# Eight conditioning pairs projected in the scan stage of a two-layer S5 / short-convolution trunk, and not in the stage that forms u

## The chip, the core and the metric

The kernel runs on one core of one Trainium2 chip. The figure that counts is the device time of one execution in microseconds (us). The engines named below are PE (TensorE, matmuls; PEld is its weight load), DVE (VectorE), ACT (ScalarE), POOL (GpSimd) and SP (SyncE, which here only issues DMAs). They run side by side and wait for each other by semaphores.

## What is computed

The reference is one inference step of two layers over 1,024 prompt tokens and 8 single-token samples, 1,024 features wide:

```python
mods = (silu(c) @ w_ada + b_ada).reshape(n, DEPTH, 2, 3, D)   # shift, scale, gate: the conditioning
# layer 0: S5 mixer
u = h @ w_in                        # h = x * (1 + scale) + shift
states = scan(a_bar, b_bar * u)     # complex, 64 groups x 64 states, over the 1,024 tokens
y = gelu(Re(c * states) + d * u);  z = y @ w_glu
m = z[:D] * sigmoid(z[D:]);  x = layer_norm(ALPHA * x + gate * m)
# then a ConvFFN, then layer 1: a gated short convolution and a ConvFFN
```

`w_ada` is 1024 x 12288. It is cut into 96 units of 128 output columns, and two units make a pair. Eight pairs are projected first of all, and the other 40 "later" pairs are spread over the stages up to the end of the scan. They hold modulations that are first read after the scan.

## The kernel before, in words

All large products are made of three matmuls on numbers that are split in a high and a low part (`WH`, `WL` from `RAW`; `HH`, `HL`). POOL splits each 128x1024 weight unit with two tensor_tensor instructions, both reading SBUF (L443 and L445 in `split_unit`).

A later pair a takes these steps. A 1 MB load fills one of two `ADA` buffers (L1028, issued by ACT). `ada_partial` is 8 matmuls on PE (L573). ACT's `take_partial` then issues the load of pair a+2 into the buffer that came free, and copies the partial sums to `EVA` (L1036). `ada_sum` is two small matmuls (L582). ACT's `take_mod` writes two `MOD` columns (L1043).

Three stages matter here.

**x stage.** h is formed while the first 4 later pairs are projected.

**u stage** (n = 0 to 7, PE loop at L653). One unit of u = h @ w_in in three thirds of 344 tokens (24 matmuls each, L593 to L595), three pairs between them, and at the end `s5_param(n)`: transposes (L634), the product k0 (L641) and two transposes (L647). DVE meanwhile forms the tables of group n in one fixed order in `s5_params`: the state input (L1538 to L1546), C times the powers of A in `PKA` (L1557 to L1566) and eight small copies that end in the signal `s_bd`, the rotation (L1583 to L1591), and last `KR` (L1596), which needs PE's k0. SP stores `PKA` to DRAM once `KR` is taken (L361), and DVE's L1557 of the next group waits until that store has landed (`s_pk`). PE waits for `KR` of the last group before the first pair of a step (`s_kr`), and for `s_bd` before k0. POOL splits one unit a step, released by the end of a step's third third (`s_up`).

**Scan stage** (j = 0 to 7, PE loop at L780). DVE turns, scans and turns back the states of eight groups of channels (`chunk_states`, `scans`, `sample_y`, `states_out`, `y_low`). PE makes the chunk inputs (L713), tokens and chunks (L691, L699), outputs (L751), the Toeplitz part (L724), sample inputs (L735, which wait for DVE's `sample_y`) and the way back (L766). Two pairs a step lie between them in steps 0 to 4, one in steps 5 and 6. ACT copies between PSUM and SBUF, and its fixed order puts `take_chunks` ahead of the second `take_mod`. SP loads the tables that were stored in the u stage.

The S5 scan is followed by the GLU and the rest of the network, 2.18 of the kernel's 2.55 milliseconds.

Of the kernel before, what the change touches and what calls it, by code (L numbers as in the profile page):

```python
# [48 lines left out]

ADA0 = 16  # L50
NG = (96 - ADA0) // 2
G_X, G_U = 4, 3
G_SCAN = (2, 2, 2, 2, 2, 1, 1)


U_S5, U_GLU, U_UP, U_SC = 8, 16, 4, 6
# [27 lines left out]
def trunk_kernel(nc, xT, cT, wada, bada, wstream, lam, bT, cS, dT, h0T, ident, stack, eye16, pmask, lnp,  # L84
                 cwf, cwc, stf, stc, yT, sfin, ssm, fb, fs1, cb, cs1):
    ctx = ExitStack()
    with ctx:
        def sem(name):
            return ctx.enter_context(nc.semaphore(name))
# [122 lines left out]
        BK = [ctx.enter_context(nc.psum_tensor(f"bank{i}", [128, 512], F32)) for i in range(8)]  # L212
# [17 lines left out]
        s_mod = sem("ada_pair_modulations_taken")  # L230
# [4 lines left out]
        s_up = sem("up_bank_done")  # L235
# [331 lines left out]
        def _(pe):  # L567
            def ada_partial(a, out):

                pe.wait_ge(s_adain[a % 2], 16 * (a // 2 + 1))  # L570
                for i in (0, 2, 4, 6, 1, 3, 5, 7):
                    g = i // 2
                    m = pe.matmul(out[32 * g:32 * (g + 1), :].rearrange("p (a n) -> p a n", a=2), SCP[:, i, :],  # L573
                                  ADA[:, a % 2, :, 128 * i:128 * (i + 1)],
                                  start=i % 2 == 0, stop=i % 2 == 1, skip_group_check=True)
                m.then_inc(s_ada, 1)

            def ada_sum(a, out):

                pe.wait_ge(s_apart, a + 1)  # L580
                for i in range(2):
                    m = pe.matmul(out[:, 9 * i:9 * (i + 1)], EVA[:, a % 2, 128 * i:128 * (i + 1)], STK[:, :],  # L582
                                  start=True, stop=True, skip_group_check=True)
                m.then_inc(s_asum, 1)

            def up_half(slot, t, k0):

                o = BK[3 * (slot % 2) + t][:, 0:TH]
                for k in range(k0, k0 + KC // 2):
                    wh = WH[:, slot, 128 * k:128 * (k + 1)]  # L590
                    wl = WL[:, slot, 128 * k:128 * (k + 1)]
                    hh, hl = HH[:, k, TH * t:TH * (t + 1)], HL[:, k, TH * t:TH * (t + 1)]
                    pe.matmul(o, wh, hh, start=k == 0, stop=False)  # L593
                    pe.matmul(o, wh, hl, start=False, stop=False)  # L594
                    m = pe.matmul(o, wl, hh, start=False, stop=k == KC - 1)  # L595
                return m
# [56 lines left out]
            for n in range(KC):  # L653
                a, slot = G_X + G_U * n, n % 2
                pe.wait_ge(s_unit, n + 1)
                if n >= 2:
                    pe.wait_ge(s_ev, 3 * n - 5)
                up_half(slot, 0, 0)
                up_half(slot, 0, 4).then_inc(s_up, 1)
                if n:  # L660
                    pe.wait_ge(s_bdtev, n)
                    pe.wait_ge(s_kr, n)
                ada_partial(a, BK[7][:, 0:256])
                if n >= 2:
                    pe.wait_ge(s_ev, 3 * n - 4)
                up_half(slot, 1, 0)
                ada_sum(a, BK[6][:, 0:18])
                ada_partial(a + 1, BK[7][:, 0:256])
                up_half(slot, 1, 4).then_inc(s_up, 1)
                pe.wait_ge(s_mod, a + 1)  # L670
                ada_sum(a + 1, BK[6][:, 0:18])
                ada_partial(a + 2, BK[7][:, 0:256])
                if n >= 2:
                    pe.wait_ge(s_ev, 3 * n - 3)
                up_half(slot, 2, 0)
                pe.wait_ge(s_mod, a + 2)
                ada_sum(a + 2, BK[6][:, 0:18])
                up_half(slot, 2, 4).then_inc(s_up, 1)
                pe.wait_ge(s_mod, a + 3)
                s5_param(n)  # L680

            def to_tokens(j):
# [11 lines left out]
            def to_chunks(j):  # L694

                pe.wait_ge(s_tokev, 2 * j + 2)
                for h in range(2):
                    for q in range(4):
                        m = pe.transpose(BK[4 + h][:, 128 * q:128 * (q + 1)],  # L699
                                         UTOK[:, 4 * h + q].rearrange("p s c -> p (s c)"), IDN[:, :])  # L700
                    m.then_inc(s_ut, 1)
# [53 lines left out]
            def back(j):  # L755

                pe.wait_ge(s_yt, 2 * (j + 1))
                if j + 2 < KC:
                    pe.wait_ge(s_utev, 2 * (j + 3))
                else:  # L760
                    pe.wait_ge(s_yf, j)
                for s in range(L):
                    for h in range(2):
                        rows = slice(64 * h, 64 * (h + 1))
                        out = BK[4 + h][:, :].rearrange("p (n s) -> p s n", s=L)[:, s, :]
                        m = pe.transpose(out, YT[rows, s, :], IDN[rows, rows])  # L766
                m.then_inc(s_yb, 1)
# [4 lines left out]
            a = G_X + G_U * KC  # L772
# [7 lines left out]
            for j in range(KC):  # L780
                n = G_SCAN[j] if j < KC - 1 else 0
                if j + 1 < KC:
                    chunk_inputs(j + 1)
                if n:
                    pe.wait_ge(s_mod, a)
                    ada_partial(a, BK[7][:, 0:256])
                if j + 2 < KC:
                    to_tokens(j + 2)
                if n:
                    ada_sum(a, BK[7][:, 256:274])  # L790
                outputs(j)
                if j + 2 < KC:
                    to_chunks(j + 2)
                if n > 1:
                    pe.wait_ge(s_mod, a + 1)
                    ada_partial(a + 1, BK[7][:, 0:256])
                if j + 1 < KC:
                    toeplitz(j + 1)
                if n > 1:
                    ada_sum(a + 1, BK[7][:, 256:274])  # L800
                if j + 1 < KC:
                    sample_inputs(j + 1)
                back(j)
                a += n


# [212 lines left out]
        def _(act):  # L1019
# [11 lines left out]
            def take_partial(a, part):  # L1031

                act.wait_ge(s_ada, a + 1)
                if a + 2 < NG:
                    load_pair(a + 2)
                act.activation(EVA[:, a % 2, :], part, ACT.Copy).then_inc(s_apart, 1)  # L1036

            def take_mod(a, sums):

                act.wait_ge(s_asum, a + 1)  # L1040
                for i in range(2):
                    u = ADA0 + 2 * a + i
                    m = act.activation(MOD[:, u, :], sums[:, 9 * i:9 * (i + 1)], ACT.Identity, bias=BADA[:, u:u + 1])  # L1043
                m.then_inc(s_mod, 1)
# [4 lines left out]
            for k in range(KC):  # L1049
# [5 lines left out]
                a = k - (KC - G_X)  # L1055
# [11 lines left out]
            def take_u(n):  # L1067

                a, part, sums = G_X + G_U * n, BK[7][:, 0:256], BK[6][:, 0:18]
                take_third(n, 0)  # L1070
                take_partial(a, part)
                take_mod(a, sums)
                take_partial(a + 1, part)
                take_third(n, 1)
                take_mod(a + 1, sums)
                take_partial(a + 2, part)
                take_mod(a + 2, sums)
                take_third(n, 2)

            def take_params(j):  # L1080
# [40 lines left out]
            def take_back(j):  # L1121

                act.wait_ge(s_ysd, j + 1)
                act.activation(UALL[:, j, SEQ:NT], SQ_[:, 6, 0:8], ACT.Gelu_apprx_tanh)
                act.wait_ge(s_yb, j + 1)
                for h in range(2):
                    m = act.activation(UALL[:, j, 512 * h:512 * (h + 1)], BK[4 + h][:, :], ACT.Copy)
                m.then_inc(s_yf, 1)
                act.drain()
                act.activation(HH[:, j, :], UALL[:, j, :], ACT.Copy).then_inc(s_hhy, 1)  # L1130
# [3 lines left out]
            a = G_X + G_U * KC  # L1134
            part, sums = BK[7][:, 0:256], BK[7][:, 256:274]
# [4 lines left out]
            for j in range(KC):  # L1140
                n = G_SCAN[j] if j < KC - 1 else 0
                if n:
                    take_partial(a, part)
                if j + 2 < KC:
                    take_tokens(j + 2)
                if n:
                    take_mod(a, sums)
                take_y(j)
                if n > 1:
                    take_partial(a + 1, part)  # L1150
                if j + 2 < KC:
                    take_chunks(j + 2)
                if n > 1:
                    take_mod(a + 1, sums)
                take_back(j)
                a += n


# [967 lines left out]
```

## Time and profile before

| | us |
|---|---|
| median of three runs | 2550.86 (2550.76 to 2556.8) |
| the profiled execution | 2549.89 |
| its span in the profile | 2548.1 |
| PE busy | 2412.0 (95%) |
| DVE busy | 1645.5 (65%) |
| ACT busy | 646.1 (25%) |
| POOL busy | 1000.7 (39%) |

The span is the time from the first to the last instruction on the core. A timeline row gives the start, the duration, the engine, the source line, what is written and read, and in brackets how long the engine was idle before it and what it waited for. The u stage runs from 72.3 to 234 us, the start of the scan stage from 234 to 247.9, and the scan stage from there to 357.7.

### The profile page before, as it was taken

What the parts mean: (1) busy time and instruction counts of PE and PEld (TensorE: products, weight loads), DVE (VectorE), ACT (ScalarE), POOL (GpSimd) and SP (SyncE); (2) the same over time, 40 slices, a digit from 0 to 9 for tenths busy, and PEclk for the clock granted to TensorE, in tenths of its full rate; (3) what the DMA queues carried; (4) which work ended last, traced back from release to release, by engine and by line L of the source; (5) the groups of instructions that cost most, each with busy time, mean ns of one, the idle gap of its engine ahead of it and who ended that gap; (6) DMA issues with size and microseconds to landing.
All of it is one profiled execution on the core that took longest, in us unless ns stands there. A gap on an engine that the chain in (4) does not pass through costs nothing.

```text
span 2548.1 us, 39720 instructions
## 1 busy us (share of the span) xinstructions
PE 2412.0 (95%) x16080; PEld 2301.3 (90%) x16080; DVE 1645.5 (65%) x2228; ACT 646.1 (25%) x1273; POOL 1000.7 (39%) x503
## 2 busy tenths in 40 slices
PE   5897979998999999999998999998899999999996
PEld 2686779988999999999997999997899999999994
DVE  7885963266566666677675643665667766666676
ACT  2222431144222222222124101115322222112223
POOL 3323004435434444444423734433734444444430
PEclk8898989999999999999999999999999999999998
DMA  8687851110111111111101211110111111111102
GB/s 312 231 295 255 303 192 68 43 42 22 45 50 50 50 50 44 48 49 43 50 34 24 74 47 53 42 42 17 58 51 43 49 50 42 50 43 46 45 26 75
DMA packets 79120, 200.98 MB, mean 79 GB/s; under 512 B 27376, under 2 KB 35312, under 8 KB 77808
## 3 DMA queue, kind: packets, MB, share of 16 engines
q1 hardware_dynamic: 62000, 155.83, 17.9%
q10 hardware_dynamic: 16960, 42.80, 4.8%
q8 instruction: 127, 2.08, 0.3%
q14 instruction: 33, 0.27, 0.0%
HBM read 177.47 MB, written 21.14 MB: 78 GB/s over the span
## 4 chain that ended last, share of the span: by engine, by line
PE 82%; DVE 7%; ACT 3%; DMA 2%; DVEq 2%; issue 1%; ACTq 0%; POOL 0%; SPq 0%; POOLq 0%
PE bank L593 18%; PE bank L595 18%; PE bank L594 17%; PE bank L830 8%; PE bank L832 7%; PE bank L831 7%; DMA ADA<-in_wada 2%; PE bank L819 1%; PE bank L821 1%; PE bank L820 1%; ACT XRAW L1215 1%; PE bank L573 1%; ACT HH L1225 1%; PE bank L872 1%; DVE TQ L1640 1%
## 5 line engine op out<-in xcount | busy, mean ns | idle before, releaser
L593 PE MATMUL bank<-HH,WH 128*128 128x344 f32 x2880 | 929.2, 323 | 17.1 <-ACT ROWS L1294 12.8
L443 POOL TENSOR_TENSOR WH<-RAW,ZERO 128x1024 fp32r<-128x1024 f32 x188 | 386.1, 2054 | 1413.7 <-PE bank L595 673.9
L594 PE MATMUL bank<-HL,WH 128*128 128x344 f32 x2880 | 923.1, 321 | 0.0
L595 PE MATMUL bank<-HH,WL 128*128 128x344 f32 x2880 | 923.0, 320 | 0.0
L593 PEld LDWEIGHTS bank<-HH,WH 128*128 128x128 f32 x2880 | 544.1, 189 | 28.1 <-issue 21.9
L594 PEld LDWEIGHTS bank<-HL,WH 128*128 128x128 f32 x2880 | 544.1, 189 | 0.0
L595 PEld LDWEIGHTS bank<-HH,WL 128*128 128x128 f32 x2880 | 544.1, 189 | 0.0
L445 POOL TENSOR_TENSOR WL<-RAW,WH 128x1024 fp32r<-128x1024 f32 x188 | 531.3, 2826 | 14.8
L1758 DVE SCALAR_TENSOR_TENSOR X<-bank,MOD,X 128x344 f32<-128x344 f32 (+1 forms) x480 | 274.2, 571 | 342.5 <-PE bank L832 240.6
L830 PE MATMUL bank<-GH,WH 128*128 128x344 f32 x1248 | 408.8, 328 | 5.4 <-DVE X L1782 5.4
L832 PE MATMUL bank<-GH,WL 128*128 128x344 f32 x1248 | 401.0, 321 | 0.0
L831 PE MATMUL bank<-GL,WH 128*128 128x344 f32 x1248 | 400.4, 321 | 0.0
L830 PEld LDWEIGHTS bank<-GH,WH 128*128 128x128 f32 x1248 | 235.2, 188 | 23.4 <-DVE X L1782 6.8
L831 PEld LDWEIGHTS bank<-GL,WH 128*128 128x128 f32 x1248 | 235.9, 189 | 0.9
L832 PEld LDWEIGHTS bank<-GH,WL 128*128 128x128 f32 x1248 | 235.7, 189 | 0.0
L1915 DVE SCALAR_TENSOR_TENSOR ROWS<-ROWS,CWF 128x1024 f32<-128x1024 f32 x88 | 185.3, 2106 | 61.0 <-ACT ROWS L1294 61.0
L1301 ACT ACTIVATE ROWS<-ROWS 128x1032 f32<-128x1032 f32 x44 | 47.1, 1070 | 625.7 <-DVE ROWS L1921 625.6
L1294 ACT ACTIVATE ROWS<-bank,CWF 128x344 f32<-128x344 f32 x264 | 174.9, 662 | 0.0
L1290 ACT ACTIVATE ROWS<-bank 128x344 f32<-128x344 f32 x264 | 124.3, 471 | 143.3 <-PE bank L595 128.5
L819 PE MATMUL bank<-HH,WH 128*128 128x344 f32 x384 | 128.5, 335 | 13.9 <-issue 8.7
L1920 DVE SCALAR_TENSOR_TENSOR ROWS<-STF,CWF,ROWS 128x8 f32<-128x8 f32 x88 | 128.1, 1456 | 14.2 <-issue 12.7
L1916 DVE SCALAR_TENSOR_TENSOR ROWS<-STF,CWF,ROWS 128x8 f32<-128x8 f32 x88 | 133.4, 1516 | 0.0
(301 smaller groups left out, 2360.0 us busy)
## 6 DMA issues: line engine op xcount, KB each, us to landing
RAW<-in_wstream SPq DMA_DIRECT2D x188, 512.0 KB, 3.2
ADA<-in_wada ACTq DMA_DIRECT2D x40, 1024.0 KB, 6.1
s_pack<-PKA SPq DMA_DIRECT2D x8, 1344.0 KB, 6.5
PKB<-s_pack SPq DMA_DIRECT2D x12, 512.0 KB, 5.6
PKB<-s_pack SPq DMA_DIRECT2D x8, 576.0 KB, 4.9
XRAW<-in_xT SPq DMA_DIRECT2D x8, 516.0 KB, 16.6
X<-in_xT SPq DMA_DIRECT2D x1, 4128.0 KB, 13.4
s_pack<-AW SPq DMA_DIRECT2D x8, 512.0 KB, 2.8
```

The costliest lines, as they stand in the source:

```text
L443: pool.tensor_tensor(WH[:, slot, :], RAW[:, slot % 2, :], bc(ZERO[:, :], [128, 1024]), ALU.add).then_inc(s_hi, 1)
L445: pool.tensor_tensor(WL[:, slot, :], RAW[:, slot % 2, :], WH[:, slot, :].bitcast(F32), ALU.subtract)\
L593: pe.matmul(o, wh, hh, start=k == 0, stop=False)
L594: pe.matmul(o, wh, hl, start=False, stop=False)
L595: m = pe.matmul(o, wl, hh, start=False, stop=k == KC - 1)
L819: pe.matmul(o, wh, hh, start=k == 0, stop=False)
L830: pe.matmul(out, wh, gh, start=q == 0, stop=False)
L831: pe.matmul(out, wh, gl, start=False, stop=False)
L832: m = pe.matmul(out, wl, gh, start=False, stop=q == 1)
L1294: act.activation(Tr[:, TH * t:TH * (t + 1)], b[:, 0:TH], ACT.Identity, bias=cwr[:, bass.ds(row, 1), 3:4].rearrange("p a b -> p (a b)"), sc ...
L1758: stt(xo, b[:, 0:w], MOD[:, gsec + o, 0:1], xo, M, A).then_inc(s_dev, 1)
L1915: stt(Tr[:, 0:SEQ], Ur[:, 1:1 + SEQ], cw[1], Tr[:, 0:SEQ], M, A)
```

## The change

Each step of the u stage projects two pairs and no longer three, and steps 0 to 6 of the scan stage project 3, 3, 3, 3, 3, 3, 2 pairs and no longer 2, 2, 2, 2, 2, 1, 1. The number of pairs stays 40. In the u stage the second `ada_sum` now stands inside the third third. In a scan step the third `ada_partial` stands between `toeplitz` and `sample_inputs`, with a wait for the second pair's `take_mod`, and its `ada_sum` stands behind `back`. On ACT the third `take_partial` precedes `take_back`, and the third `take_mod` follows it.

```diff
--- before.py
+++ after.py
@@ -49,8 +49,8 @@
 
 ADA0 = 16
 NG = (96 - ADA0) // 2
-G_X, G_U = 4, 3
-G_SCAN = (2, 2, 2, 2, 2, 1, 1)
+G_X, G_U = 4, 2
+G_SCAN = (3, 3, 3, 3, 3, 3, 2)
 
 
 U_S5, U_GLU, U_UP, U_SC = 8, 16, 4, 6
@@ -668,15 +668,12 @@
                 ada_partial(a + 1, BK[7][:, 0:256])
                 up_half(slot, 1, 4).then_inc(s_up, 1)
                 pe.wait_ge(s_mod, a + 1)
-                ada_sum(a + 1, BK[6][:, 0:18])
-                ada_partial(a + 2, BK[7][:, 0:256])
                 if n >= 2:
                     pe.wait_ge(s_ev, 3 * n - 3)
                 up_half(slot, 2, 0)
+                ada_sum(a + 1, BK[6][:, 0:18])
+                up_half(slot, 2, 4).then_inc(s_up, 1)
                 pe.wait_ge(s_mod, a + 2)
-                ada_sum(a + 2, BK[6][:, 0:18])
-                up_half(slot, 2, 4).then_inc(s_up, 1)
-                pe.wait_ge(s_mod, a + 3)
                 s5_param(n)
 
             def to_tokens(j):
@@ -798,9 +795,14 @@
                     toeplitz(j + 1)
                 if n > 1:
                     ada_sum(a + 1, BK[7][:, 256:274])
+                if n > 2:
+                    pe.wait_ge(s_mod, a + 2)
+                    ada_partial(a + 2, BK[7][:, 0:256])
                 if j + 1 < KC:
                     sample_inputs(j + 1)
                 back(j)
+                if n > 2:
+                    ada_sum(a + 2, BK[7][:, 256:274])
                 a += n
 
 
@@ -1073,8 +1075,6 @@
                 take_partial(a + 1, part)
                 take_third(n, 1)
                 take_mod(a + 1, sums)
-                take_partial(a + 2, part)
-                take_mod(a + 2, sums)
                 take_third(n, 2)
 
             def take_params(j):
@@ -1152,7 +1152,11 @@
                     take_chunks(j + 2)
                 if n > 1:
                     take_mod(a + 1, sums)
+                if n > 2:
+                    take_partial(a + 2, part)
                 take_back(j)
+                if n > 2:
+                    take_mod(a + 2, sums)
                 a += n
 
 
```

On PE, in step 0 of the u stage (unchanged rows around; L582 is `ada_sum`, L573 `ada_partial`, L593 to L595 the u product), the difference reads:

```order
 L594 MATMUL bank<-HL,WH 128x344
 L595 MATMUL bank<-HH,WL 128x344
-L582 MATMUL bank<-STK,EVA 128x9 x2
-L573 MATMUL bank<-ADA,SCP 32x256 x8
 L593 MATMUL bank<-HH,WH 128x344
 L594 MATMUL bank<-HL,WH 128x344
```

One sum and one partial of ten instructions are gone, and the same piece is missing in each of the eight steps.

On PE, one full scan step of the kernel before, from the chunk inputs (L713) to the next step's:

```order
L713 MATMUL bank<-UT,PKB 64x128 x16
L573 MATMUL bank<-ADA,SCP 32x256 x8
L691 MATMUL bank<-IDN,UALL 128x128 x8
L582 MATMUL bank<-STK,EVA 128x9 x2
L744 MATMUL bank<-H,PKB 128x32 x2
L751 MATMUL bank<-PKB,GS 128x128 x16
L699 MATMUL bank<-IDN,UTOK 128x128 x8
L573 MATMUL bank<-ADA,SCP 32x256 x8
L724 MATMUL bank<-TT,UT 128x128 x8
L582 MATMUL bank<-STK,EVA 128x9 x2
L735 MATMUL bank<-UM,PKB 128x32 x2
L766 MATMUL bank<-IDN,RAW 128x64 x16
```

The second half of the same step in the changed kernel, whose line numbers are three lower here (L732 is the sample inputs, L763 the way back, L710 the next chunk inputs):

```order
L696 MATMUL bank<-IDN,UTOK 128x128 x8
L573 MATMUL bank<-ADA,SCP 32x256 x8
L721 MATMUL bank<-TT,UT 128x128 x8
L582 MATMUL bank<-STK,EVA 128x9 x2
L573 MATMUL bank<-ADA,SCP 32x256 x8
L732 MATMUL bank<-UM,PKB 128x32 x2
L763 MATMUL bank<-IDN,RAW 128x64 x16
L582 MATMUL bank<-STK,EVA 128x9 x2
L710 MATMUL bank<-UT,PKB 64x128 x16
L573 MATMUL bank<-ADA,SCP 32x256 x8
```

A third partial now stands ahead of the sample inputs, and its sum ahead of the next step's chunk inputs.

On ACT, the same step of the changed kernel from `take_y` (L1118) to the first pair of the next step (L1038 is the copy of partial sums, L1045 `take_mod`, L1108 `take_chunks`, L1127 and L1130 `take_back`):

```order
L1118 ACTIVATE RAW<-bank 128x4x8x16 x2
L1030 DMA ADA<-in_wada 128x2x1024
L1038 ACTIVATE EVA<-bank 128x256
L1108 ACTIVATE UT<-bank 128x512 x2
L1045 ACTIVATE MOD<-bank,BADA 128x9 x2
L1030 DMA ADA<-in_wada 128x2x1024
L1038 ACTIVATE EVA<-bank 128x256
L1124 ACTIVATE UALL<-SQ_ 128x8
L1127 ACTIVATE UALL<-bank 128x512 x2
L1130 ACTIVATE HH<-UALL 128x1032
L1045 ACTIVATE MOD<-bank,BADA 128x9 x2
```

The second DMA and copy of partial sums and the last row are new in the step.

## Rows read from the trace of the kernel before

**Rows 1.** First line of the profile page.
```profile
span 2548.1 us, 39720 instructions
```

**Rows 2.** Window of a scan step: us; busy PE, PEld, DVE, ACT, POOL; PEclk, DMA, GB/s.
```profile
279.68:292.83 13.15, 12.49 (x162) 10.63 (x160) 12.45 (x29) 6.78 (x17) 0.00 (x0) 1.00 0.95 330
```

**Rows 3.** Chain that ended last, 88 to 138 us: start, duration, what.
```profile
98.30 10.68 DMA ADA<-in_wada
```

**Rows 4.** PE timeline, u step n = 3: start, us, line, out<-in.
```profile
141.47 1.07 PE L573 MATMUL bank<-ADA,SCP 128*32 128x256 f32 x16
144.46 0.51 PE L582 MATMUL bank<-STK,EVA 128*128 128x9 f32 x4
...
149.14 1.07 PE L573 MATMUL bank<-ADA,SCP 128*32 128x256 f32 x16 [0.75 <-DMA ADA<-in_wada]
...
154.46 1.03 PE L634 MATMUL bank<-IDN,BR 128*128 128x128 f32 x8
```

**Rows 5.** Timeline, DVE's rotation of step 0 beside POOL's split.
```profile
90.07 1.95 POOL L443 TENSOR_TENSOR WH<-RAW,ZERO 128x1024 fp32r<-128x1024 f32 x1 [12.95 <-PE bank L595]
90.34 2.23 DVE L1586 TENSOR_TENSOR AW<-TP 128x512 f32<-128x512 f32 x1
92.10 2.73 POOL L445 TENSOR_TENSOR WL<-RAW,WH 128x1024 fp32r<-128x1024 f32 x1
92.64 2.74 DVE L1588 TENSOR_TENSOR TP<-AW 128x512 f32<-128x512 f32 x1
```

**Rows 6.** Timeline, DVE and POOL in one u step, from KR to KR.
```profile
137.46 0.27 DVE L1596 COPY KR<-bank 128x112 f32<-128x112 f32 x1 [2.69 <-PE bank L641]
...
145.35 0.76 DVE L1557 TENSOR_TENSOR TP<-AP_,CR 128x576 f32<-128x576 f32 x1 [1.40 <-DMA s_pack<-PKA]
...
154.48 0.69 DVE L1591 TENSOR_TENSOR AW<-TP 128x512 f32<-128x512 f32 x1
154.71 2.21 POOL L443 TENSOR_TENSOR WH<-RAW,ZERO 128x1024 fp32r<-128x1024 f32 x1 [14.80 <-PE bank L595]
...
156.64 0.27 DVE L1596 COPY KR<-bank 128x112 f32<-128x112 f32 x1 [1.47 <-PE bank L641]
```

**Rows 7.** The KR copies: ns min/median/max, first and last start.
```profile
L1596 DVE COPY KR<-bank x8: 268/274/275, 96.7 to 233.7; 128x112 f32<-128x112 f32 x8
```

**Rows 8.** The stores of PKA (L361), 70 to 235 us.
```profile
DMA to landing us min/median/max: 5.2/6.5/7.0
```

**Rows 9.** PE timeline, end of a scan step with two pairs.
```profile
287.77 0.60 PE L735 MATMUL bank<-UM,PKB 128*128 128x32 f32 x4 [0.66 <-DVE SQ_ L1675]
288.31 0.71 PE L766 MATMUL bank<-IDN,RAW 64*128 64x64 f32 x16
288.95 1.97 PE L713 MATMUL bank<-UT,PKB 128*64 128x128 f32 x32
290.85 1.07 PE L573 MATMUL bank<-ADA,SCP 128*32 128x256 f32 x16
```

**Rows 10.** ACT timeline, same step.
```profile
286.80 1.08 ACT L1108 ACTIVATE UT<-bank 128x512 f32<-128x512 f32 x2 [1.15 <-PE bank L724]
287.77 0.43 ACT L1043 ACTIVATE MOD<-bank,BADA 128x9 f32<-128x9 f32 x2
...
290.22 1.07 ACT L1130 ACTIVATE HH<-UALL 128x1032 fp32r<-128x1032 f32 x1
```

**Rows 11.** PE timeline: last instructions of scan step 0, the chunk inputs of group 2.
```profile
275.80 1.97 PE L713 MATMUL bank<-UT,PKB 128*64 128x128 f32 x32
```

**Rows 12.** Chain that ended last, 340 to 368 us.
```profile
344.81 1.21 DVE HL L1679
```

**Rows 13.** DMA, 279.68 to 319.1: queue, packets, MB, share; issues, KB, us to landing.
```profile
q1 hardware_dynamic: 5845, 6.70, 54.8%
q10 hardware_dynamic: 1632, 6.29, 42.0%
...
ADA<-in_wada ACTq DMA_DIRECT2D x6, 1024.0 KB, 8.2
```

## Prediction, made before the changed kernel was run

> **What bounds the kernel now.** I read the stage windows and the chain of waits first, then the timelines of one u step and one scan step on every engine. PE carries the chain almost everywhere, but the change touches 285 us in which it shares that role. The span is 2548.1 us [rows 1].
>
> In the u stage PE is the latest engine and does all its work in a row. One step goes from a first pair at 141.47 to the end of its third third at 154.46 [rows 4], 13.0 us. In it PE waits once, 0.75 us for the third pair's load; this load begins only when the first pair has freed its buffer. Such a wait stands in every step from n = 1 on (seven in all), and the first is the great one: the load issued at 98.30 takes 10.68 us [rows 3], against a step in which everything else was ready some 5 us sooner. Close behind PE comes a loop of DVE and a DMA. From one `KR` (137.46) DVE waits for the store of `PKA` until 145.35, and from there works without a gap to the end of L1591 at 155.17 [rows 6]: 7.9 + 9.8 = 17.7 us. Then it waits 1.47 us for PE's k0. The eight `KR` stand at 96.7 to 233.7 [rows 7], so a step takes 137.0/7 = 19.6 us on average. POOL's split starts at 154.71, when DVE has its last rotation instruction in flight [rows 6]. That order is what I take to be decisive.
>
> In the scan stage DVE is the bound: 12.45 us busy of 13.15. PE is nearly as full, with 12.49 us, and the DMA engines are busy 95% [rows 2]. PE's one idle stretch in the step is 0.66 us ahead of the sample inputs [rows 9].
>
> **Edit 1: a pair less in each u step.** PE loses one partial (1.07 us) and one sum (0.51 us) [rows 4]; by start-to-start they are about 1.5 us together. It loses the 0.75 us wait too, since every load now has a whole step. From first pair to end of the third third PE needs 13.0 - 1.5 - 0.75 = 10.7 us, and by itself it could do a step in 19.2 (137.46 to 156.64 [rows 6]) less 2.25, that is 17.0 us. If this were all, seven steps would save 7 x (19.6 - 17.0) = 18 us. The moved sum is covered by twelve matmuls before the wait for its result, so it costs nothing; without that cover it would cost about 1 us a step. ACT has one load, one copy and one `take_mod` less and is no bound.
>
> What is late next is DVE's loop. Without any disturbance it needs 17.7 us in the step shown. The store lands between 5.2 and 7.0 us after its issue, median 6.5 [rows 8]. The shown step lies near the top of that; the first pair's load now comes right behind the store, as at 98.30 [rows 3]. So I take 7.5 us in place of 7.9 for the wait, ends 6.5 and 8.2. Undisturbed the loop would be 7.5 + 9.8 = 17.3 us, already longer than PE's 17.0. So PE catches up with DVE and is then held at its wait for `KR` ahead of the first pair. From there the third third ends 10.7 us later, which is some 11.2 us after the start of `KR` (its two instructions take 0.4), and releases POOL's split. At that moment DVE is in the middle of its unbroken 9.8 us, which run from 7.5 to 17.3.
>
> What a split costs there stands in step 0 of the kernel before. Beside L443 and L445, two rotation instructions take 2.23 and 2.74 us [rows 5], while the last of the same kind takes 0.69 [rows 6]. The loss is 1.54 + 2.05 = 3.6 us, and each blocked instruction ends about 0.55 us after POOL's. In the later steps before, the split fell into DVE's waits for k0 and for the store, and cost nothing.
>
> The Trainium skill (SBUF — State Buffer, Who interferes with whom) says that a DVE instruction with two SBUF inputs and a GpSimd instruction that reads SBUF exclude each other for a whole instruction. The trace agrees with it here. By the rule alone the loss can be as long as both POOL instructions, 1.95 + 2.73 = 4.7 us, and the step 1.1 us longer.
>
> I take 3.6 us, from the only rows that show it, and bound it by 1.5 (one of the two POOL instructions collides) and 4.7 (DVE gets nothing done beside 1.95 + 2.73 us of POOL). The step becomes 7.5 + 9.8 + 3.6 = 20.9 us. PE then idles about 4 us a step. Its clock may fall for a while after such a pause; that delays POOL by a microsecond or two but not out of DVE's 9.8 us, so I put nothing in for it. Seven steps take 146.3 us against 137.0: **+9.3 us**. With 20.3 to 22.0 a step it is +5 to +17. Between the last `KR` and the scan the same splits, load and clearing remain, so I take no difference (ends -1 and +1).
>
> **Edit 2: the third pair in a scan step.** It starts only when `take_mod` of the second pair is done. On ACT that stands behind `take_chunks` and ends at 288.20 [rows 10], where before the sample inputs started at 287.77 [rows 9]. So PE starts the third partial at 288.2, is through at 289.25, and everything behind moves by 1.5 us; the sum behind `back` adds 0.5. The chunk inputs of the next step move by 2.0 us, from 288.95 to 290.95. The 0.66 us idle is used up in this. The last `take_mod` (0.43 us) now stands behind L1130, which ended at 291.29 and moves to 292.8. The next first pair waits for it until 293.2, while PE would be there at 290.85 + 2.0 = 292.85: another 0.4. PE's step is 13.15 + 2.0 + 0.4 = 15.5 us, and DVE's 13.15 no longer bounds.
>
> The DMA engines give nearly the same figure. Both queues took 54.8 + 42.0 = 96.8% of 39.4 us in three steps [rows 13], 12.7 us a step; six conditioning loads took 42.0%, 2.8 us each, so a third makes 15.5. A load that is issued behind the second pair is now wanted at the very next first pair, about half a step later, and it takes 8.2 us to land [rows 13]. With two limits on the same number, I add 0.4: **15.9 us**, ends 15.1 (no wait for ACT or a load) and 16.5.
>
> The first scan step moves the chunk inputs of group 2 from 275.80 [rows 11] to about 277.7. Five full steps later those of group 7 begin at 277.7 + 5 x 15.9 = 357.2. The way back of step 5 ends 0.5 before, at 356.7. ACT needs 2.3 us from there (289.02 to 291.29 [rows 9, 10]), and DVE's L1679, which stood at 344.81 on the chain [rows 12], starts at 359.0: **+14.2 us**, with +10 and +17 at the ends. The last two steps are as before, since step 6 is bound by DVE. Nothing after the scan reads these modulations earlier or later than before.
>
> **Sum.** +9.3 + 14.2 = +23.5 us on an execution of 2549.89 us, which is 2573.4. The median of the runs stands 1.0 above that execution, so **2574 us**, 0.9% slower. About 0.3% (7.6 us) is what a measurement here tells from no change.
>
> **Rivals.**
>
> *A. POOL does not reach DVE's tables, or costs one instruction at most.* For it: in six of seven steps before, the split cost nothing. Against it: PE is the faster loop after the change, and step 0 shows the collision. Undisturbed, the step is 17.3, so the u stage gives 7 x (17.3 - 19.6) = -16, and with +14 for the scan the time is **2549**: no change. With one instruction blocked the step is 18.8, the u stage -5.5, and the time **2560**. Chances 0.13 and 0.13.
>
> *B. Faster.* The scan step hides the third pair: its 1.5 us on PE use the 0.66 idle and cost 0.9 for five and a half steps, +5, since ACT and loads keep up; and the u stage runs at PE's 17.0, -18. The time is **2538**. It decides whether PE waits behind `take_chunks`, at 288.2 or at 287.1, and whether DVE stays free of POOL. Against it stand [rows 5, 10]. Chance 0.07.
>
> *C. The loads become the bound of the scan.* Small packets and loads slow each other beyond the additive sum, the landing goes from 8.2 to 10 us and the step to 17.5, +22 for the scan, and 2549.9 + 9.3 + 22 + 1.0 gives **2582**. For it: 95% busy before. Against it: the shares add up well so far. Chance 0.08.
>
> **How the numbers follow.** The forecast holds 0.59, with its own range 2566 to 2582. Slower by over 0.3% are the forecast, C and half of A's second case: 0.73. Within 0.3% are A's first case and the rest of the second: 0.20. Faster: 0.07. The range 2551 to 2584 leaves out B, most of A's first case and a little above, about 0.2.
>
> **What would show it.** Right: the distance between two `KR` is 20 to 22 us from n = 1 on; L443 and L445 begin 11 to 12 us after a `KR`, with DVE instructions of 2 us or more beside them behind L1557; PE waits for `KR` or `s_bd`, and for no load in the u stage. In the scan, steps of 15.5 to 16.5 us, PE waiting for MOD before the third partial, DVE idle 2 to 3 us a step. Wrong: KR distances at or under 18.8 (the collision fails), or a scan step near 14.

## The result and the profile after

The changed kernel takes 2581.66 us (median of 4 runs, 2577.47 to 2589.06) against 2550.81 us. The ratio is 1.0123, 95% interval 1.0105 to 1.0140: slower by 30.9 us where 23 were forecast, inside the range. The profiled execution has a span of 2580.3 us against 2548.1 [rows 1], so 32.2 us are to be found in it.

The `KR` copies of the changed kernel (ns min/median/max, first and last start), against [rows 7]:

```profile
L1600 DVE COPY KR<-bank x8: 267/268/268, 97.7 to 246.8; 128x112 f32<-128x112 f32 x8
```

From first to last they take 149.1 us instead of 137.0, so the u stage is **12.1 us** longer with 8 pairs less in it: 21.3 us a step. One step of it, DVE and POOL from the timeline, against [rows 6]:

```profile
118.96 0.27 DVE L1600 COPY KR<-bank 128x112 f32<-128x112 f32 x1
...
126.21 0.76 DVE L1561 TENSOR_TENSOR TP<-AP_,CR 128x576 f32<-128x576 f32 x1 [2.56 <-DMA s_pack<-PKA]
...
131.76 1.90 POOL L443 TENSOR_TENSOR WH<-RAW,ZERO 128x1024 fp32r<-128x1024 f32 x1 [17.88 <-PE bank L595]
131.83 2.37 DVE L1587 TENSOR_TENSOR TP<-AW 128x512 f32<-128x512 f32 x1
133.74 2.73 POOL L445 TENSOR_TENSOR WL<-RAW,WH 128x1024 fp32r<-128x1024 f32 x1
134.13 2.88 DVE L1588 TENSOR_TENSOR TP<-AW 128x512 f32<-128x512 f32 x1
...
139.83 0.27 DVE L1600 COPY KR<-bank 128x112 f32<-128x112 f32 x1
```

The split falls into the rotation, and two instructions that take 0.69 us alone take 2.37 and 2.88. DVE no longer waits for k0 ahead of `KR`; the bracket of rows 6 is gone. In other steps the split comes earlier against DVE's work and meets the end of `PKA` and the small copies. These rows are from such a step:

```profile
109.06 2.00 POOL L443 TENSOR_TENSOR WH<-RAW,ZERO 128x1024 fp32r<-128x1024 f32 x1 [14.76 <-PE bank L595]
109.39 2.29 DVE L1570 SCALAR_TENSOR_TENSOR PKA<-TP 128x576 f32<-128x576 f32 x1
111.14 2.74 POOL L445 TENSOR_TENSOR WL<-RAW,WH 128x1024 fp32r<-128x1024 f32 x1
111.60 2.32 DVE L1575 COPY BD<-BB 64x64 f32<-64x64 f32 x1
113.85 0.18 DVE L1576 TENSOR_SCALAR PKA<-CR 64x64 f32<-64x64 f32 x1
```

Then `s_bd` is late and PE idles ahead of k0. The waits of 90 to 250 us (us in total, times, longest):

```profile
DVE TP L1561 <- DMA s_pack<-PKA: 22.1, 7, 3.8
...
PE bank L641 <- DVE PKA L1576: 17.0, 4, 5.6
...
PE bank L573 <- issue: 8.9, 4, 2.6
```

PE idles 25.9 us there, four times ahead of k0 and four times ahead of the first pair, and never for a load in the u stage. The waits of the kernel before for `ADA` [rows 3, 4] are gone. Here is one of each kind. "issue" stands here for the wait for `KR`, since PE starts 0.5 us after the `KR` of 97.67:

```profile
98.17 1.07 PE L573 MATMUL bank<-ADA,SCP 128*32 128x256 f32 x16 [2.62 <-issue]
...
114.80 1.10 PE L641 MATMUL bank<-PKA,BD 128*32 128x128 f32 x16 [4.95 <-DVE PKA L1576]
```

The steps take turns. After each of the three long waits for `s_bd` (5.0 to 5.6 us) PE comes to the next first pair 1.9 to 3.2 us behind `KR`, and that step's split falls behind `s_bd`. Then k0 is in time, and PE is held at `KR` again.

In the scan stage the PE timeline shows the chunk inputs of groups 1 to 7; the last of them answers to 341.53 us before.

```profile
276.46 1.97 PE L710 MATMUL bank<-UT,PKB 128*64 128x128 f32 x32 [2.08 <-DMA PKB<-s_pack]
...
291.83 1.97 PE L710 MATMUL bank<-UT,PKB 128*64 128x128 f32 x32
...
307.64 1.97 PE L710 MATMUL bank<-UT,PKB 128*64 128x128 f32 x32
...
323.11 1.97 PE L710 MATMUL bank<-UT,PKB 128*64 128x128 f32 x32
...
338.59 1.97 PE L710 MATMUL bank<-UT,PKB 128*64 128x128 f32 x32
...
354.82 3.68 PE L710 MATMUL bank<-UT,PKB 128*64 128x128 f32 x32
...
372.58 1.97 PE L710 MATMUL bank<-UT,PKB 128*64 128x128 f32 x32
```

Six steps take 96.1 us. Before, the same six went from 262.10 to 341.53, 79.4 us, so the scan steps cost **16.7 us**. Two quiet ones take 15.5 (307.64 to 338.59), as worked out. The end of such a step, PE and then ACT, against [rows 9, 10]:

```profile
320.37 1.07 PE L573 MATMUL bank<-ADA,SCP 128*32 128x256 f32 x16 [1.14 <-ACT MOD L1045]
...
323.11 1.97 PE L710 MATMUL bank<-UT,PKB 128*64 128x128 f32 x32
325.28 1.07 PE L573 MATMUL bank<-ADA,SCP 128*32 128x256 f32 x16 [0.20 <-ACT MOD L1045]
```
```profile
318.91 1.09 ACT L1108 ACTIVATE UT<-bank 128x512 f32<-128x512 f32 x2 [1.15 <-PE bank L721]
319.88 0.43 ACT L1045 ACTIVATE MOD<-bank,BADA 128x9 f32<-128x9 f32 x2
```

PE waits 1.14 us until ACT is through with `take_chunks` and the second `take_mod`. The last two of the six steps are longer. In the fifth the third pair's load is late by 1.3 us (as it also is in the first), and behind it PE ran at the lower of its two clocks for a few microseconds, as the L710 of 3.68 us shows. An experiment below has the same slow stretch without a late load. The windows show both (columns as in [rows 2]):

```profile
307.64:323.11 15.47, 14.12 (x181) 11.56 (x180) 12.63 (x29) 7.50 (x20) 0.00 (x0) 1.00 1.05 355
...
354.82:372.58 17.76, 16.61 (x181) 13.29 (x180) 12.47 (x27) 7.09 (x19) 0.00 (x0) 0.85 0.95 308
```

DVE is idle 2.8 us in the quiet step, and the DMA share is 1.05 where it was 0.95.

On the chain, DVE's L1679 (L1683 here) stood at 344.81 [rows 12] and now starts at 374.41, 29.6 us later:

```profile
374.41 1.23 DVE L1683 TENSOR_TENSOR HL<-UALL,HH 128x1032 fp32r<-128x1032 f32 x1 [1.48 <-ACT HH L1130]
```

The GLU begins at 398.03 us, 30.7 later than before (367.37). The sum is 1.0 us before the first `KR`, 12.1 in the u steps, 1.3 from there to the chunk inputs of group 1, and 16.7 in the scan steps; the last group gives 0.4 back. The remaining 1.5 us lie behind the scan, where nothing changed; the runs of one kernel differ by more (2550.49 to 2556.8 us before).

### The profile page after: what moved, and what is told of

It reads as the page before. It is cut to its first block, busy times and chain, and to the rows that moved or that the text cites. A ratio compares the mean times of both kernels' runs of the same rounds, so it can differ in the third digit from the quotient of the medians.

```text
span 2580.3 us, 39718 instructions
## 1 busy us (share of the span) xinstructions
PE 2421.1 (94%) x16080; PEld 2311.4 (90%) x16080; DVE 1659.3 (64%) x2228; ACT 647.3 (25%) x1273; POOL 1004.3 (39%) x503
## 3 DMA queue, kind: packets, MB, share of 16 engines
q1 hardware_dynamic: 62000, 155.83, 17.8%
q8 instruction: 127, 2.08, 0.3%
## 4 chain that ended last, share of the span: by engine, by line
PE 80%; DVE 7%; ACT 4%; DMA 3%; DVEq 3%; issue 1%; SPq 1%; ACTq 1%; POOL 0%; POOLq 0%
PE bank L593 17%; PE bank L595 16%; PE bank L594 16%; PE bank L832 8%; PE bank L834 7%; PE bank L833 7%; DMA s_pack<-PKA 2%; PE bank L821 1%; PE bank L823 1%; PE bank L822 1%; DMA ADA<-in_wada 1%; ACT XRAW L1219 1%; ACT HH L1229 1%; PE bank L573 1%; PE bank L874 1%
## 5 line engine op out<-in xcount | busy, mean ns | idle before, releaser
L443 POOL TENSOR_TENSOR WH<-RAW,ZERO 128x1024 fp32r<-128x1024 f32 x188 | 385.7, 2052 | 1440.9 <-PE bank L595 677.5
L593 PE MATMUL bank<-HH,WH 128*128 128x344 f32 x2880 | 930.2, 323 | 17.3 <-ACT ROWS L1298 12.8
L595 PE MATMUL bank<-HH,WL 128*128 128x344 f32 x2880 | 924.5, 321 | 0.0
L593 PEld LDWEIGHTS bank<-HH,WH 128*128 128x128 f32 x2880 | 545.6, 189 | 24.6 <-issue 19.6
L595 PEld LDWEIGHTS bank<-HH,WL 128*128 128x128 f32 x2880 | 545.4, 189 | 0.0
L445 POOL TENSOR_TENSOR WL<-RAW,WH 128x1024 fp32r<-128x1024 f32 x188 | 533.4, 2837 | 14.7
L1294 ACT ACTIVATE ROWS<-bank 128x344 f32<-128x344 f32 x264 | 124.7, 472 | 151.4 <-PE bank L595 136.7
```

Of the source, the lines that this page charges most:

```text
L443: pool.tensor_tensor(WH[:, slot, :], RAW[:, slot % 2, :], bc(ZERO[:, :], [128, 1024]), ALU.add).then_inc(s_hi, 1)
L445: pool.tensor_tensor(WL[:, slot, :], RAW[:, slot % 2, :], WH[:, slot, :].bitcast(F32), ALU.subtract)\
```

## The experiments

Each is compared with the kernel before, run on the same chip in the same series.

### Each part alone

The u stage alone leaves out the eight pairs that it no longer projects:

```diff
-NG = (96 - ADA0) // 2
+NG = (96 - ADA0) // 2 - 8
-G_SCAN = (3, 3, 3, 3, 3, 3, 2)
+G_SCAN = (2, 2, 2, 2, 2, 1, 1)
+pool.memset(MOD[:, 80:96, :], 0.0)
```

> Two pairs in each u step as in the changed kernel, and the scan stage of the kernel before; eight pairs are projected nowhere and their modulations are zero, so the output is not the reference's. Theory 1 (PE becomes free, is held at KR, and POOL's split then blocks DVE's tables): the distance between two KR is 21.3 us as in the changed kernel (before 19.6), and the time is 12 to 14 us above before, about 2564, although eight loads, partials and sums are gone. Rival (the u stage loses nothing by itself; the whole loss is in the scan stage): 2533 to 2551.

Measured 2566.53 us against 2551.86, ratio 1.0063 (1.0046 to 1.0080): 14.7 us slower (12 to 14 expected) with 8 of 40 pairs and their 8 MB of loads simply left out. The copies:

```profile
L1601 DVE COPY KR<-bank x8: 267/268/269, 97.9 to 245.8; 128x112 f32<-128x112 f32 x8
```

147.9 us, 21.1 a step. The rival falls: the u stage is slower by itself.

The scan stage alone keeps three pairs in each u step and projects eight of the pairs twice, so that the scan still has twenty. Against the changed kernel (shortened; `take_mod` uses the same c):

```diff
-G_X, G_U = 4, 2
+G_X, G_U = 4, 3
-NG = (96 - ADA0) // 2
+NG = (96 - ADA0) // 2 + 8
-wada[ADA0 + 2 * a: ...]
+c = a if a < 40 else a - 8
+wada[ADA0 + 2 * c: ...]
```

> The u stage of the kernel before (three pairs a step) and the scan stage of the changed kernel (three pairs a step); the eight extra pairs are ones that are projected a second time into the same columns. Theory 1: the two parts add. The u stage is as before (KR 137 us from first to last), the scan steps take 15.5 to 16.2 us, and the time is 17 us above before, about 2568. Rival (the scan loses because it starts late or at a low clock after the longer u stage): under 2560.

Measured 2566.9 us, ratio 1.0060 (1.0043 to 1.0077), 15.0 us slower, where 17 were expected. The `KR` stand at 96.5 to 232.9 us, as before. The six scan steps go from 260.95 to 356.82 us, 95.9 us, and are as long as in the changed kernel although the stage starts 15 us earlier. The parts add: 14.7 + 15.0 = 29.7 against 30.9.

One of these steps took 17.7 us, at a granted clock of 0.85, and here no load was late just ahead of it. PE had waited 1.15 us for ACT, as it does in every quiet step:

```profile
320.25 1.07 PE L573 MATMUL bank<-ADA,SCP 128*32 128x256 f32 x16 [1.15 <-ACT MOD L1049]
...
323.66 3.68 PE L713 MATMUL bank<-UT,PKB 128*64 128x128 f32 x32
```

### POOL's split moved to where DVE waits

```diff
 for n in range(2, U_S5):
     pool.wait_ge(s_up, 3 * (n - 1))
+    pool.wait_ge(s_kr, n - 1)
     split_unit(n, n % 2)
```

Unit 8 gets the same wait. First in the changed kernel:

> The changed kernel, but POOL's split of units 2 to 8 also waits for the step's KR, so that it falls into DVE's wait for the store and the state-input part. Theory 1: no DVE instruction of rotation or PKA is over 1 us, the distance between two KR falls from 21.3 to about 17.9 (7.9 to the store's landing and 9.8 of work, and a little), step 0 gains 3.6 as well, and the time falls by 22 to 27 us against the changed kernel, to about 2556, near the kernel before. Rival (the store that lands late, or PE's clock, makes the step long): at most 5 us gained, 2577.

Measured 2561.58 us, ratio 1.0047 (1.0032 to 1.0061): 20 of the 30.9 us are gone by one wait that is added. The timeline of one step, DVE and POOL:

```profile
111.24 0.27 DVE L1603 COPY KR<-bank 128x112 f32<-128x112 f32 x1
...
111.78 2.40 POOL L443 TENSOR_TENSOR WH<-RAW,ZERO 128x1024 fp32r<-128x1024 f32 x1 [13.14 <-issue]
112.35 2.38 DVE L1546 TENSOR_TENSOR TP<-AR,BB 128x512 f32<-128x512 f32 x1
114.26 2.71 POOL L445 TENSOR_TENSOR WL<-RAW,WH 128x1024 fp32r<-128x1024 f32 x1
114.80 2.72 DVE L1548 TENSOR_TENSOR BR<-TP 128x512 f32<-128x512 f32 x1
...
119.85 0.76 DVE L1564 TENSOR_TENSOR TP<-AP_,CR 128x576 f32<-128x576 f32 x1 [0.19 <-issue]
```

The same two collisions are there, with the same 2.4 and 2.7 us. They now lie in the 7.9 us in which DVE had to wait for the store, and cost 0.7 us of the 3.6: the table work begins 8.6 us after `KR`. Six steps take 18.3 us each. The last takes 22.2, since unit 9 was left at its old place; there a TENSOR_SCALAR of the small ones takes 2.33 us. The store takes 6.8 us to land (median) against 6.9 in the changed kernel, so it does not make the 21.3. The expected 22 to 27 us were not reached in full. The profiled execution (2568.93 us) was the slowest of the five. In it the scan stage began 22.3 us earlier than in the changed kernel, and gave 5.7 back, since one step took 19.6 us with a load that was 3.4 us late, and two more ran at a granted clock of 0.85 to 0.86:

```profile
268.91 1.93 PE L576 MATMUL bank<-ADA,SCP 128*32 128x256 f32 x16 [3.40 <-DMA ADA<-in_wada]
273.77 3.68 PE L713 MATMUL bank<-UT,PKB 128*64 128x128 f32 x32
```

Then in the kernel before:

> The kernel before with the same extra wait of POOL. Theory 1: the split cost only in step 0 there (3.6 us, of which PE waited 1.2), so the time is 0 to 3 us lower, about 2549. Rival (POOL and DVE hurt each other in each step in the kernel before too): 2540 or lower.

Measured 2545.86 us against 2551.86, ratio 0.9976 (0.9967 to 0.9986): faster than both kernels. This is more than the 0 to 3 us expected and less than the rival's. The `KR` distances are 18.4 us in four steps and 18.5 in one, where the kernel before has 18.7 to 19.9 behind its first step. The difference is a wait of PE, not work of DVE. In each of those steps before, PE waits 0.2 to 1.4 us for the third pair's load, and the step less this wait is 18.4 us every time (19.18 - 0.75 [rows 4, 6]). In the four steps of 18.4 here PE waits for no load. Why the load lands in time once the split has moved is not shown. In this execution, the slowest of the ten (2551.98 us), a load in step 1 was 2.9 us late and that step took 22.7; the `KR` are no closer together over all, 136.7 us.

The rival is right in one thing: in the kernel before, POOL blocked one DVE instruction in each step behind the first. It cost nothing, since DVE had to wait for the store or for k0 afterwards (1.5 to 3.1 us for k0 in each of these steps):

```profile
137.50 2.41 POOL L445 TENSOR_TENSOR WL<-RAW,WH 128x1024 fp32r<-128x1024 f32 x1
137.96 2.49 DVE L1538 TENSOR_TENSOR TP<-AR,BB 128x512 f32<-128x512 f32 x1
```

### More work for PE in the u stage

Shortened:

```diff
 ada_sum(a + 1, BK[6][:, 0:18])
+for k in range(KC // 2):      # results unused
+    pe.matmul(BK[7][:, 0:TH], wh, hh, ...)   # x3
 up_half(slot, 2, 4).then_inc(s_up, 1)
```

> The changed kernel with twelve repeated matmuls (1.9 us) in the third third of each u step, into a bank that is overwritten later. PE's own step is then 18.9 us and POOL's split begins 1.9 us later after KR. Theory 1 (PE is held at KR, and the split still falls inside DVE's 9.8 us): KR to KR stays at 20.5 to 21.5 us and the time within 3 us of 2581. Rival (what is missing is the work that kept PE slow enough, as in the kernel before): KR to KR near 19.5 us, and 10 us or more gained.

Measured 2577.4 us, ratio 1.0110 (1.0081 to 1.0139), 4 us below the changed kernel, within the scatter of both. The u stage is another matter:

```profile
L1607 DVE COPY KR<-bank x8: 259/266/270, 98.0 to 238.7; 128x112 f32<-128x112 f32 x8
```

It is 8.4 us shorter (140.7 instead of 149.1) with 15 us of useless matmuls in it. The expected 20.5 to 21.5 us a step hold in four of seven. In three (137.92 to 156.53 is one, 18.6 us) the split starts with the last rotation instruction, and the blocked 1.6 us are all that it costs:

```profile
154.16 1.90 POOL L443 TENSOR_TENSOR WH<-RAW,ZERO 128x1024 fp32r<-128x1024 f32 x1 [13.91 <-PE bank L595]
154.32 2.28 DVE L1602 TENSOR_TENSOR AW<-TP 128x512 f32<-128x512 f32 x1
156.13 2.73 POOL L445 TENSOR_TENSOR WL<-RAW,WH 128x1024 fp32r<-128x1024 f32 x1
156.53 0.26 DVE L1607 COPY KR<-bank 128x112 f32<-128x112 f32 x1
```

So neither expectation held in full: the loop moves between the two kinds of step. The rival is right that PE's lost work is part of the loss. What the work did was to keep the split late. Of the 8.4 us the profiled execution loses 3.1 again in the scan steps (99.2 us against 96.1), where one load was 2.7 us late and one step ran at a granted clock of 0.87.

### What holds the scan step

ACT's order, then half of each scan-stage load (shortened), then both:

```diff
 take_y(j)
+if n > 1:
+    take_mod(a + 1, sums)
 if j + 2 < KC:
     take_chunks(j + 2)
-if n > 1:
-    take_mod(a + 1, sums)
```

> The changed kernel with ACT's second take_mod ahead of take_chunks. Theory 1, as the prediction had it (PE's order and the DMA engines set the same 15.5 us): PE waits about 0.6 us less before the third partial, but waits for loads come in its place, the scan step stays at 15.3 to 15.6 us, and the time is within 3 us of the changed kernel's 2581. Rival (only PE's wait behind take_chunks makes the step long): 14.9 us a step, 4 us or more gained.

```diff
-act.dma_start(ADA[:, a % 2], wada[...])
+w = 1024 if a < G_X + G_U * KC + 2 else 512
+act.dma_start(ADA[:, a % 2, :, 0:w], wada[..., 0:w])
```

> The changed kernel, with the conditioning loads of the scan stage cut to their first half (the rest of the buffer is stale, so that half of the projection's weights there are wrong). Theory 1: the steps that wait for a load lose that wait, the quiet steps stay at 15.5 us by PE's order, so 1 to 4 us are gained, 2578 to 2580. Rival (the DMA engines alone bound the scan): a step falls towards 13.2 to 14 us and 10 us or more are gained.

> Both edits. Theory 1: with both limits lowered the scan step falls to 14.8 to 15.0 us, and 4 to 7 us are gained against the changed kernel, more than by the two edits alone together. Rival: no more than with half loads alone, if something else (DVE, the load's latency) holds the step.

| | us | ratio (95%) | six scan steps, us |
|---|---|---|---|
| changed kernel | 2581.66 | 1.0123 (1.0105 to 1.0140) | 96.1 |
| take_mod first | 2577.01 | 1.0095 (1.0079 to 1.0112) | 94.5 |
| half loads | 2577.91 | 1.0097 (1.0080 to 1.0114) | 94.4 |
| both | 2572.88 | 1.0075 (1.0058 to 1.0092) | 89.1 |

The scan steps are the distances between the chunk inputs of groups 1 and 7. With `take_mod` first, PE waits for a load in four of the six steps, where in the changed kernel it did in two. Where no load is late, as in the last, it waits 0.52 us for ACT and the step takes 14.84 us. Rows of that kernel's PE timeline:

```profile
336.30 1.07 PE L573 MATMUL bank<-ADA,SCP 128*32 128x256 f32 x16 [1.06 <-DMA ADA<-in_wada]
...
341.57 1.07 PE L573 MATMUL bank<-ADA,SCP 128*32 128x256 f32 x16 [0.56 <-DMA ADA<-in_wada]
...
366.34 1.07 PE L573 MATMUL bank<-ADA,SCP 128*32 128x256 f32 x16 [0.52 <-ACT MOD L1045]
```

The steps at a granted clock of 1.00 are those to compare. In the changed kernel the quiet ones take 15.5 us. With `take_mod` first the last four take 15.2 on average, load waits included. With half loads alone no load is late and they stay at 15.5. With both they fall to 14.85. So ACT's order holds the quiet step at 15.5, the loads hold it at about 15.2 once ACT's order is gone, and both must go. The 7.0 us that both edits take from the six steps, where the single edits give 1.6 and 1.7, are not all of this kind: six quiet steps of 15.5 would be 92.9 us, and 3.2 us of the changed kernel's 96.1 are mostly a low clock and late loads, which the kernel with both edits did not have. In the times the single edits differ from the changed kernel by 4.7 and 3.8 us (at most 3, and 1 to 4, were expected), both by 8.8 (4 to 7 expected), hardly more than the two alone together. The changed kernel ran in another series, and the intervals of the single edits overlap with its own; the step lengths decide here. What remains of the 14.85 us is mostly PE's own work: 14.1 us busy in a quiet step of the changed kernel, 12.5 before [rows 2].

### A mixed version

POOL's splits of units 2 to 9 behind `KR`, and one pair moved instead of eight, from u step 1 to scan step 5:

```diff
-G_X, G_U = 4, 3
-G_SCAN = (2, 2, 2, 2, 2, 1, 1)
+G_X, G_U = 4, (3, 2, 3, 3, 3, 3, 3, 3)
+G_SCAN = (2, 2, 2, 2, 2, 2, 1)
```

> The kernel before with POOL's splits of units 2 to 9 behind KR, and one pair moved: u step 1 projects two pairs, scan step 5 two. Theory 1: in the kernel with the extra wait alone the KR distances are 18.4 us but for the one around step 1 (22.7, a late load and k0) and the last (22.0, a split that still collides). Both fall to about 18.4, the scan step 5 keeps DVE's 13.15 us, the start of the scan is later by 2 us against the last KR, so that 5 to 7 us are gained against that kernel, about 2540 and 10 below before. Rival (the split behind KR in the last step delays the scan by all it gains, and step 1 keeps a wait of another kind): within 2 us of 2546.

> The kernel before with POOL's extra wait, once more beside the mixed version. Theory 1: 4 to 7 us below before, as in the first series (2545.9 against 2551.9), and 5 to 7 us above the mixed version. Rival (the first series' gain was scatter between chips): within 2 us of before.

Measured in one series of five rounds: the mixed version 2544.25 us, ratio 0.9974 (0.9963 to 0.9985); the kernel before with the extra wait 2545.78 us, ratio 0.9983 (0.9973 to 0.9992); before 2550.16. Both are faster than before, so the gain of the first series was no scatter. The 1.5 us between them, where 5 to 7 were expected, are less than the scatter, so the mixed version's rival holds: the pair moved gives nothing that can be measured. The scan of the mixed version runs at 12.9 us in its first step and 13.1 in every other. Its u step 1 keeps a wait (20.5 us, with a load 3.15 us late and DVE waiting 2.09 for k0), and in this series the other kernel's step 1 took 18.4 us by itself, so the 22.7 of the first series was not a fixed cost.

## Why the prediction was right, and where its sizes were off

**The u stage: right in mechanism, 2.8 us too small.** PE, freed, was held at `KR` and `s_bd`; the split moved into DVE's table work; the collision costs what step 0 had shown [rows 5]. The average step is 4.7 us of work to the end of the state input, 22.1/7 = 3.2 waiting for the store, 9.8 of work and 3.6 that remain of 21.3. The mis-sized term is the wait for the store: 7.9 us from `KR`, not 7.5. It was lowered from the 7.9 of [rows 6] on the strength of the landing times alone, while the argument beside it (the load comes right behind the store, as in step 1) spoke for 7.9. It was 7.25 to 8.5 us over the seven steps, 7.9 on average. The stores now land in 6.2 to 7.5 us, median 6.9, against 5.2 to 7.0 [rows 8]. That POOL's place is the cause, and not the store or the clock, is shown by the moved split.

**Two readings were coarser than the kernel.** The prediction held PE at `KR` in every step and let L443 begin 11 to 12 us behind it. This came in three of seven steps (11.4 us); in the other four the split began 12.8 to 14.1 us behind `KR`, still inside the 9.8 us, so the loss was the same. And the clock, for which nothing was put in, did fall: 0.84 to 0.92 granted in five of the seven steps. In one of them the second pair came 1.6 us later behind `KR` for it, as supposed, and the split still hit. PE's own step held: the unchanged u step without late loads took 18.4 us, which is 19.2 less the 0.75 that the prediction took off, and 1.5 less is its 17.0.

**What blocks.** The forecast bounded the collision by 1.5 and 4.7 us and took 3.6. The small copies and TENSOR_SCALARs are blocked too (2.32 and 2.33 us for instructions of 0.18), so the loss is about the same wherever in the 9.8 us the split falls: 3.6 to 3.9 us in each of the seven steps.

**The scan: right, 1.0 us too small.** The 14.2 us were reckoned at DVE's L1679, which moved by 29.6 us; less the 14.4 that the scan stage began later, that is 15.2. At the chunk inputs of group 7 the same sum says 357.2 - 341.53 = 15.7 against the 16.7 measured. 15.5 us for a quiet step was exact. The average of the five full steps was 16.1 and not 15.9, and the first moved by 1.7 where it was given 1.9. ACT's order and the loads were each refuted as the sole cause. Not in the sum: the lower clock, which made one step 17.8 us. The 0.4 added to a step for late loads covered 2.0 of the 3.2 us by which the five steps exceeded 15.5; that it paid for a low clock is luck. Behind L1679 the last steps were to stay as they were; they lost 1.1 us.

**Between the stages** I took no difference, with ends of -1 and +1; it was 1.3 us. PE waits 2.08 us for a table's load ahead of the chunk inputs of group 1, and 1.01 before. The same stretch took 28.9 to 31.0 us in the six traces with two pairs in each u step and the split at its old place, 28.4 in the kernel before. The 1.0 us before the first `KR` is scatter as far as is known: in those six traces it starts at 96.7 to 98.0 us. The 8.7 us between 23.5 and 32.2 are then 2.8 in the u steps, 1.0 in the scan up to L1679, 1.1 behind it, 1.3 and 1.0 here, and 1.5 behind the scan.

Rival A falls by the `KR` distances, B by the same and by the waits for MOD. C is right only in that loads come late in single steps; the median landing stayed at 8.1 us against 8.2 [rows 13].

## What to carry to other kernels

Taking work from the engine that looks like the bound moves what it releases. Follow each of its signals to the new time, and ask which engine is then in the middle of unbroken work; here a weight split that had cost nothing in seven steps came to lie on the critical loop in all of them. Place such a release behind a signal of the engine that it would disturb, in a stretch where that engine waits anyway. And when two engines are 95% full, a gap of 0.66 us on one of them does not hold an operation of 1.5.

## What had not been expected of the hardware

In single scan steps PE's chunk inputs took 3.68 us instead of 1.97, at a granted clock of 0.85 over the step. In the changed kernel this came behind a late load: PE had been idle 1.30 us and busy 14.73 of 16.23 us in the step ahead of it. But a load wait of 1.29 us in its first step, and waits of 1.1 to 1.2 us for ACT in others, left the clock at 1.00. In the kernel with the scan part alone a wait of 1.15 us for ACT was followed by the same slow stretch, so a late load is not what it takes. With half loads the clock was 0.99 over 275 to 370 us against 0.96, with the same waits of 1.15 us for ACT. With both edits, where no wait in these steps was over 0.52 us, it was 1.00. What decides was not settled.
